# Q-projection row groups among the index heads, a bisection block counted by ScalarE, and earlier x and attention loads

## The diff under test

- Of the q projection, the row groups 0 to 3 are computed between the dots of the index heads, in PSUM banks 6 and 7, copied by ScalarE into the first 2048 columns of `R2` and stored from there. The projection stage keeps 28 prompt row groups and four sample groups, its loops unrolled.
- The index dots use three pairs of PSUM banks instead of four. The rectified heads go to four buffers instead of two, so ScalarE may be up to four units ahead of VectorE.
- In the bisection ScalarE counts block 2 (384 columns) with a second Sign pass; VectorE counts five blocks. The steps go with all 32 events of the stage, the sample groups included.
- x and the index weights are loaded behind the first two constants instead of behind all. The row scales are computed for tiles 0 to 3 first, then for the rest; ScalarE copies both halves of the transposes of tiles 4 to 8.
- The wait for `wsel` moves behind the first page transposes. The page copies of ScalarE and VectorE wait until the early groups are stored.
- The gated attention is loaded in three parts, two of them during the scan.

```diff
-        relu = [WK[:, 1024 * n:1024 * n + 1024] for n in range(2)]
+        relu = [WK[:, 1024 * n:1024 * n + 1024] for n in range(4)]
+        early = [R2[:, 512 * n:512 * n + 512] for n in range(4)]
...
+        EARLY = 4
+        EVENTS = [(a, t) for a in range(4) for t in range(NT + 1) if a or t >= EARLY]
+        STEPS = []
+        for n, counts in zip(BLOCKS, ((2, 2, 2, 2), (2, 1, 2, 1), (1, 1, 1, 1), (1, 1, 1, 1), (0, 1, 0, 1), (0, 0, 0, 0))):
+            for count in counts:
+                STEPS.append((STEPS[-1][1] if STEPS else 0, (STEPS[-1][1] if STEPS else 0) + count))
+        STEPS.append((STEPS[-1][1], KT * EARLY))
+        ENDS = [[t for t in range(EARLY) if a < KT * (t + 1) <= b] for a, b in STEPS]
...
 # SyncE
-                for dst, src in loads:
+                loads = [loads[0], loads[-1]] + loads[1:-1]
+                for n, (dst, src) in enumerate(loads):
+                    if n == 2:
+                        for t in range(NT + 1):
+                            x_t = ...
+                            sp.dma_start(xt[0:rows(t), t, :], x_t).then_inc(s_x[t], 16)
+                        sp.dma_start(Wq[:, :, 0:NIDX - H], w_v[:, :, C_QI:C_QI + NIDX - H]).then_inc(s_w[0], 16)
...
+                    sp.dma_start(dst, src).then_inc(s_first if n < 2 else s_const, 16)
...
+                for t in range(EARLY):
+                    sp.wait_ge(s_early_out, t + 1)
+                    sp.dma_start(proj[0, t * P:(t + 1) * P, :], early[t]).then_inc(s_early_stored, 16)
...
 # TensorE
+                def early_steps(a, b):
+                    for t, k in (divmod(n, KT) for n in range(a, b)):
+                        if k == 0 and t >= 2:
+                            pe.wait_ge(s_early_out, t - 1)
+                        ins = pe.matmul(ps[:, 6 + t % 2, :], hT[:, k, t * P:t * P + P], W[:, 1, k, :], start=(k == 0), stop=(k == KT - 1))
+                        if k == KT - 1:
+                            ins.then_inc(s_early, 1)
+                pe.wait_ge(s_w[1], 16)
                 for u in range(0, NU, 2):
                     n, h = UNITS[u]
-                    if u >= 4:
-                        pe.wait_ge(s_relu, u - 2)
+                    if u >= 2:
+                        pe.wait_ge(s_relu, u - 1)
...
-                            ins = pe.matmul(ps[:, 2 * ((u + e) % 4) + c // 512, 0:w], QIT[rws, h // 2, n * P:(n + 1) * P],
+                            ins = pe.matmul(ps[:, 2 * ((u + e) % 3) + c // 512, 0:w], QIT[rws, h // 2, n * P:(n + 1) * P],
...
+                    early_steps(*STEPS[u // 2])
+                early_steps(*STEPS[NU // 2])
...
-                pe.wait_ge(s_wsel, 2)
                 for u in range(4):
                     page_transposes(u)
+                    if u == 0:
+                        pe.wait_ge(s_wsel, 2)
+                        pe.wait_ge(s_early_out, EARLY)
...
 # ScalarE
+                def early_evac(t):
+                    act.wait_ge(s_early, t + 1)
+                    nc.scalar.copy(early[t], ps[:, 6 + t % 2, :]).then_inc(s_early_out, 1)
...
                 for u, (n, h) in enumerate(UNITS):
...
+                    if u % 2 == 1 and u >= 3:
+                        for t in ENDS[(u - 3) // 2]:
+                            early_evac(t)
                     act.wait_ge(s_dot, u + 1)
-                    if u >= 2:
-                        act.wait_ge(s_scores, u - 1)
+                    if u >= 4:
+                        act.wait_ge(s_scores, u - 3)
...
+                act.wait_ge(s_early_stored, 16 * EARLY)
...
+                for n, (a, t) in enumerate(EVENTS):
...
+                    act.wait_ge(s_mid, n + 1)
+                    nc.scalar.activation(sjunk, SS, ACT.Sign, bias=nmid[0:NS, 6:7], accum_out=cnt[0:NS, 6:7]).then_inc(s_signs, 1)
+                    nc.scalar.activation(junk[:, offs[FIRST_SEL]:offs[FIRST_SEL + 1]], SC[:, offs[FIRST_SEL]:offs[FIRST_SEL + 1]],
+                                         ACT.Sign, bias=nmid[:, 0:1], accum_out=cnt[:, 0:1]).then_inc(s_signs, 1)
...
 # VectorE
+                row_scales(0, 0, 4)
+                for t in range(4):
+                    normalise(t)
+                    if t:
+                        dve.wait_ge(s_xT, t)
+                        V.tensor_copy(hT[:, 4:8, (t - 1) * P:t * P], ps[:, 2 * t - 1, :].rearrange("p (k r) -> p k r", k=4)).then_inc(s_hB, 1)
...
+                row_scales(1, 4, NT + 1)
+                for t in range(4, NT + 1):
+                    normalise(t)
+                dve.wait_ge(s_const, 16 * 16)
...
+                dve.wait_ge(s_early_stored, 16 * EARLY)
                 dve.wait_ge(s_wi_in, 2 * 16)
...
-                        for k, n in enumerate(BLOCKS):
+                        for k, n in list(enumerate(BLOCKS))[1:]:
...
-                        dve.wait_ge(s_signs, j * 16 + q + 1)
+                        dve.wait_ge(s_signs, j * 32 + 2 * q + 2)
...
 # SyncE, in the scan
+                    if n == 4:
+                        for par in range(2):
+                            sp.wait_ge(s_att_stored[par], 64)
+                        sp.wait_ge(s_chunk_T, 4)
+                        sp.dma_start(attT[:, :, P:4 * P], atts[:, :, P:4 * P]).then_inc(s_att_in[1], 16)
+                    if n == 7:
+                        sp.wait_ge(s_chunk_T, 8)
+                        sp.dma_start(attT[:, :, 4 * P:SEQ], atts[:, :, 4 * P:SEQ]).then_inc(s_att_in[2], 16)
```

More of the change, by code:

```diff
@@ L342, in build @@
         s_const = sem("s_const")
+        s_first = sem("s_first")
+        s_hC = sem("s_hC")
         s_x = [sem(f"s_x{t}") for t in range(NT + 1)]
@@ L378, in build @@
         s_proj = sem("s_proj")
+        s_early = sem("s_early")
+        s_early_out = sem("s_early_out")
+        s_early_stored = sem("s_early_stored")
         s_stage_stored = [sem(f"s_stage_stored{n}") for n in range(3)]
@@ L458, in quad @@
             return [NS // 2 * (k // 4) + 4 * j + k % 4 for j in range(4)]
+        EARLY = 4
+        EVENTS = [(a, t) for a in range(4) for t in range(NT + 1) if a or t >= EARLY]
+        STORES = [1 + len(range(n, len(EVENTS), 3)) for n in range(3)]
+        STEPS = []
[4 more added lines that the diff above has]
+        ENDS = [[t for t in range(EARLY) if a < KT * (t + 1) <= b] for a, b in STEPS]
         QBANK = (4, 6, 7, 7, 7, 7, 7, 7)
@@ L519, in _ @@
                     sp.dma_start(ptab[:, g:g + 1], src).then_inc(s_const, 16)
[L520 to L523, removed]
                 sp.dma_start(Wq[:, :, NIDX - H:NIDX], w_v[:, :, C_DT:C_DT + H]).then_inc(s_wsm, 16)
@@ L542, in _ @@
                 sp.dma_start(scn, i["state_conv"][0].rearrange("b w c -> (b w) c")).then_inc(s_carried, 16)
[L543 to L553, removed]
+                for n, (a, t) in enumerate(EVENTS):
+                    sp.wait_ge(s_bank, n + 4)
+                    sp.dma_start(proj[a, t * P:t * P + rows(t), :], stage[n % 3][0:rows(t), :]).then_inc(s_stage_stored[n % 3], 16)
+                    if t == NT:
+                        sp.wait_ge(s_proj, n + 1)
+                        c = (1024, 1536, C_X, C_X + 512)[a]
+                        sp.dma_start(W[:, (a + 1) % 2], w_v[:, :, c:c + 512]).then_inc(s_w[(a + 1) % 2], 16)
                 sp.wait_ge(s_slots_T, 1)
                 for n in range(3):
-                    sp.wait_ge(s_stage_stored[n], 16 * 13)
+                    sp.wait_ge(s_stage_stored[n], 16 * STORES[n])
+                sp.wait_ge(s_early_stored, 16 * EARLY)
                 q_tiles, k_tiles = (proj[a, 0:SEQ, :].rearrange("(t p) n -> p t n", p=P) for a in range(2))
@@ L576, in _ @@
                 for t in range(NT + 1):
-                    n = 36 + t
+                    n = len(EVENTS) + t
                     sp.wait_ge(s_bank, n + 4)
@@ L593, in _ @@
                 for n in range(3):
-                    sp.wait_ge(s_stage_stored[n], 16 * 16)
+                    sp.wait_ge(s_stage_stored[n], 16 * (STORES[n] + 3))
                 for n in range(2):
@@ L637, in _ @@
             def _(pe):
[L638 to L643, removed]
+                pe.wait_ge(s_first, 32)
                 for t in range(NT + 1):
                     m, pair = rows(t), 2 * (t % 4)
-                    if t == 3:
-                        pe.wait_ge(s_bias_tables, 2)
                     pe.wait_ge(s_xn, t + 1)
@@ L650, in _ @@
                         pe.wait_ge(s_hA, t - 3)
-                        pe.wait_ge(s_hB, t - 3)
+                        pe.wait_ge(s_hB, min(4, t - 3))
+                    if t == NT:
+                        pe.wait_ge(s_hC, 1)
                     for k in range(KT):
@@ L656, in _ @@
                 pe.wait_ge(s_hA, NT + 1)
-                pe.wait_ge(s_hB, NT + 1)
+                pe.wait_ge(s_hC, NT - 3)
+                pe.wait_ge(s_const, 16 * 16)
+                pe.matmul(ps[0:H, 6, 0:384], relb[:, :], hots[:, 0:384], start=True, stop=True)
+                for t in range(TD):
```

(154 more changed lines are left out.)

8 lines of the change are left out of this document (3 added, 5 removed).

## The computation

```python
h = rmsnorm(x, g_pre)
q, k, v, ga, qi, ki, wi, z, xbc, dt = split_proj(h @ w_in)
# index scores, causal within the prompt:
dots = einsum('bthd,bsd->bths', qi, ki_all) * D_IDX ** -0.5
scores = einsum('bths,bth->bts', relu(dots), wi)
_, sel = lax.top_k(scores, n_top)            # n_top = 256
att = attend_selected(q, k[sel], v[sel], ...)
...
out = concatenate([att * silu(ga), ssm], -1) @ w_out
y = x + rmsnorm(out, g_post)
```

## The kernel as it stood

| | before |
|---|---|
| median of 3 runs | 1166.12 us (1164.26 to 1167.73) |
| profiled execution, its own time | 1157.84 us |
| span in the profile | 1156.0 us |
| PE busy | 1001.7 us, 87% |
| DVE busy | 789.0 us, 68% |
| ACT busy | 466.4 us, 40% |
| POOL busy | 262.0 us, 23% |
| HBM | 103.23 MB read, 24.35 MB written |

### Profiler output for the unedited kernel

One profiled execution on the slowest core, in us unless ns is written; L12 is line 12 of the kernel. 1 busy time (PEld: TensorE's weight loads), 2 busy tenths in 40 slices (PEclk: granted clock), 3 DMA queues, 4 the chain that ended last, 5 costly groups with the idle time before them and its releaser, 6 DMA issues. The chain is left out here.

```text
span 1156.0 us, 13690 instructions
## 1 busy us (share of the span) xinstructions
PE 1001.7 (87%) x4687; PEld 536.2 (46%) x4687; DVE 789.0 (68%) x1614; ACT 466.4 (40%) x786; POOL 262.0 (23%) x271
## 2 busy tenths in 40 slices
PE   1899666899999999899999965778887998799997
PEld 0677323344444444444444543445565553554442
DVE  1612685589888889988997528998987674733222
ACT  4212672346666565224554525655663120300000
POOL 0000000000000000004423347976651776000000
PEclk9999898999999999899999976899999999779999
DMA  8200302300313030206001457755458766532210
GB/s 278 83 5 4 147 1 95 128 28 36 113 37 112 37 111 37 85 7 241 38 20 46 133 157 222 224 163 143 131 153 271 218 207 177 221 105 73 75 49 31
DMA packets 66692, 128.40 MB, mean 111 GB/s; under 512 B 10356, under 2 KB 27180, under 8 KB 66116
## 3 DMA queue, kind: packets, MB, share of 16 engines
q1 hardware_dynamic: 55108, 85.31, 21.8%
q0 software_dynamic: 11520, 42.29, 12.4%
HBM read 103.23 MB, written 24.35 MB: 110 GB/s over the span
## 5 line engine op out<-in xcount | busy, mean ns | idle before, releaser
L794 PE MATMUL ps<-WA,hT 128*128 128x512 f32 x512 | 222.5, 597 | 0.2 <-ACTq L1013 0.2
L1277 DVE TENSOR_SCALAR_CACHE_REDUCE R<-scores,bracket 128x384 f16<-128x384 f32 (+2 forms) x192 | 169.0, 943 | 1.1
L794 PEld LDWEIGHTS ps<-WA,hT 128*128 128x128 f32 x512 | 97.5, 191 | 122.5 <-issue 122.2
L622 POOL TENSOR_TENSOR WK<-WK,pt 128x512 f16<-128x512 f16 x32 | 48.1, 1515 | 381.6 <-DVE WK L1321 381.6
L1031 ACT ACTIVATE XB<-XB,bracket 32x4100 f16<-32x4100 f32 x32 | 118.6, 3707 | 0.0
L845 PE MATMUL ps<-hT,WA 128*128 128x512 f32 x256 | 115.3, 606 | 0.0
L845 PEld LDWEIGHTS ps<-hT,WA 128*128 128x128 f32 x256 | 48.5, 194 | 58.9 <-issue 58.7
L1627 POOL DMA_INDIRECT hT<-in_cache_v,row_index x64 | 64.9, 1015 | 28.8 <-PE ps L1744 14.1
L1627 POOL DMA_INDIRECT hT<-in_cache_k,row_index x64 | 67.9, 1061 | 10.7 <-issue 9.2
L2295 DVE TENSOR_SCALAR rope_sb<-rope_sb 128x1 f32<-128x1 f32 (+2 forms) x11 | 1.7, 153 | 96.3 <-ACT R L2061 94.9
L685 PE MATMUL ps<-WA,hT 128*128 128x296 f32 x256 | 65.0, 413 | 0.4 <-ACT hT L950 0.4
(11 more groups left out here) (383 smaller groups left out, 1711.7 us busy)
## 6 DMA issues: line engine op xcount, KB each, us to landing
WA<-in_w_in SPq DMA_DIRECT2D x7, 2048.0 KB, 8.7
XB<-in_x_prompt SPq DMA_DIRECT2D x16, 512.0 KB, 7.3
out_proj<-QIT SPq DMA_DIRECT2D x32, 256.0 KB, 2.0
QIT<-out_proj SPq DMA_DIRECT2D x32, 256.0 KB, 4.0
XB<-out_proj SPq DMA_DIRECT2D x6, 1024.0 KB, 9.8
xbc_t<-R SPq DMA_DIRECT2D x8, 528.0 KB, 3.0
out_y_prompt<-R SPq DMA_DIRECT2D x8, 512.0 KB, 2.8
XB<-xbc_t SPq DMA_DIRECT2D x1, 2560.0 KB, 12.1
```

The lines of the kernel that those rows point to most:

```text
L622: nc.gpsimd.tensor_tensor(OBV[par][:, 1, :, :].rearrange("p c (b t) -> p c b t", t=TD), OB[par].rearrange("p c (b t) -> p c b t", t=TD), p ...
L794: ins = pe.matmul(ps[0:m, t % 3, :], hT[:, k, t * P:t * P + m], W[:, buf, k, :], start=(k == 0), stop=(k == KT - 1))
L1277: V.tensor_scalar(junk[:, offs[n]:offs[n] + L], SC[:, offs[n]:offs[n] + L], mid[:, k:k + 1], None, ALU.is_ge, ALU.add, accum_out=cnt[:, k: ...
```

## Forecast, written ahead of the run

TensorE was taken to bound the projection stage and index blocks 2 and 3, VectorE the later blocks; -27.6 + 3 + 6 - 10 - 1 = about -30 us, from 1166.1 to 1136 us, range 1125 to 1148.

## Timing with the edit

Run time went down by 1.4%.

The changed kernel takes 1150.63 us (median of 4 runs, 1148.99 to 1151.84) against 1166.92 us before; the ratio is 0.9862, 95% interval 0.9828 to 0.9896, so it is 16 us faster. The profiled execution took 1151.84 us, its span is 1150.0 us. Single executions scatter by several microseconds (the kernel before: 1160.32 to 1175.1 us in 7 runs on one chip), and the profiled execution of before was one of the shortest. So the parts are compared by stage, with a second trace of each kernel from the experiments.

A forecast was written before the change was run, and what follows sets the result against it.

The forecast's parts named there:

- Projection stage: Projection stage, where TensorE never waits: four row groups of 6.9 us leave it, minus 27.6 us; the bisection follows.
- The choice of keys starts later: Behind the bisection: its last step hangs on the sample event, choice about 6 us later against TensorE, about 3 us showing.
- The start: Kernel start: x ahead of sixteen constant loads and row scales from four tiles bring the index projection about 10 us earlier.
- The index heads: Among the index heads: the early groups reappear, the last eight k steps hide behind VectorE's reductions, about 6 us growth.
- Blocks 2 and 3: Index heads, blocks 2 and 3: take 14 k steps, TensorE becomes the limit, the stage grows about 6 us.
- Blocks 4 to 7: Index heads, later blocks: stay with VectorE, which four rectified buffers help; no size of their own.
- The strongest way to the other side: Dots with three bank pairs drain slowly, index stage +30 us, page copies slip, start undone: about 1172 us; slower, chance 0.02.
- Attention loads: Attention loads at the end: gain perhaps 1 us.
- the 20 us that the sum gave them: Early row groups: 20 us forecast; the sum has -27.6 us in the projection stage and +6 us among the heads.

## Looking back

### Why the prediction was wrong

The forecast was 1136 us, 30 us faster; measured were 1150.63 us, 16 us faster. The main cause of what was measured: taking four row groups out of the projection stage made it 27 us shorter, and putting the same matmuls among the index heads made those 17 us longer, so most of the move was paid back. The new start saves another 9 us. Point by point, with the means of two traces of each kernel:

- **Projection stage, forecast -27.6 us: right.** 26.8 us less (from 236.89 and 234.91 to 208.29 and 209.99 us). The matmuls kept their distance of 0.431 us, and the bisection, with ScalarE counting one block more, never held TensorE up.
- **The choice of keys starts later, forecast +3 us: the start was right, the cost isn't shown.** The choice starts 5.9 us later against TensorE, as forecast, but TensorE's wait for it stayed the same (2.1 and 3.8 us before, 2.3 and 2.8 us after). The two stages behind it, x/B/C and z, became 2.0 us longer, though not by this: over eight traces of six kernels they took 210.9 to 213.9 us where the choice started 3.3 us ahead of the first x/B/C matmul, and 210.9 to 213.1 us where it started 2.6 us behind it.
- **The start, forecast -10 us: nearly right.** 8.9 us less to the first index dot. The index projection itself begins 8.7 us earlier in both pairs of traces; what its first tiles take after that scatters with the granted clock. Over all six traces with the new start the first dot comes 7.1 us earlier in the mean (113.7 to 117.7 us).
- **The index heads, forecast +6 us: the step that failed; +17.1 us** (58.7 to 75.8 us from the first dot to the end of VectorE's reductions). The trace before already left no room for 6 us: 24 woven k steps of 0.86 us are 20.6 us of work, and all of TensorE's waits among the heads were 9.6 us, so some 11 us at least had to show up to the last dot, where 18.5 us did. The step had two errors.
  - *Blocks 2 and 3.* I counted on TensorE having idle time that would take in half of the 14 woven k steps. They cost 11.0 us (12.4 to 23.4 us), nearly their full 14 x 0.86 = 12.0 us. Before, a pair of heads took 1.4 to 1.7 us there, of which 0.92 to 1.13 us were dots; TensorE's waits of 0.3 to 0.6 us were each shorter than one step. With six of these steps moved away, the two blocks fell to 18.5 us.
  - *Blocks 4 to 7.* I wrote that they stay with VectorE and that four rectified buffers help. They grew by 7.5 us (34.4 to 41.9 us) up to the last dot, and VectorE, which stood idle for 5 us between its first and its last sum before, then did for 22 us: it was no longer the limit. In blocks 4 and 5 (4.0 us of it) the woven steps leave TensorE no pause. In blocks 6 and 7 (3.5 us) the three pairs of PSUM banks do the harm: the dots of two heads (1.99 us) and ScalarE's evacuation of the first of them (1.11 us of waiting) no longer overlap, so a pair of block 7 takes 3.10 us, where it took about 2.5 us before. The four buffers alone, with four bank pairs and no woven work, gained 0.9 us (57.80 against 58.7 us).
- **What woven steps cost depends on where they stand.** With one step after every pair of heads, six steps moved from blocks 2 and 3 to blocks 6 and 7, the heads took 71.04 us instead of 75.8: the moved steps fit into the waits for banks, and blocks 6 and 7 took 22.4 us with eight steps as with two. The kernel took 1139.92 us instead of 1150.3 to 1150.6, of which these 4.8 us explain half.
- **The strongest way to the other side**, slow draining of the dots with three bank pairs, was real, but the woven matmuls, which the forecast counted as part of the harm, held it back. With three pairs and no woven work the heads took 84.08 us at a granted clock of 0.50 for 53.5 us, and the kernel 1183.28 us; with four pairs and no woven work 57.80 us and 1155.32 us. So with three pairs the heads were shorter with the woven matmuls (75.8 us) than without them.
- **Attention loads, forecast -1 us: nothing.** With the loads put back behind the scan the kernel took 1149.98 us, and 1150.28 us with them in it.
- **Not foreseen:** the sample scores became 2.9 us shorter. The prompt attention, whose code is the same, was 4.9 us longer in the mean of two traces. Single executions differ by nearly as much there (190.2 and 194.3 us before), but all six traces with the new code took longer (194.5 to 200.1 us), also the two without the early groups (194.5 and 197.3 us). An effect of the change is possible but not shown. The scatter is also why the sum by stages (13 us faster) and the medians (16 us) differ.

Without the woven groups the kernel with all the rest of the change took 1155.32 us. By the medians they are worth about 5 us, by the stages 10 us, not the 20 us that the sum gave them; that is most of the missing part of the forecast.

### What to carry to other kernels

Work moved into an engine's idle time is free only in the slots where that engine waits for something else. Set the work against the sum of the waits first (here 20.6 us against 9.6 us), then read the waits unit by unit, and put each piece where a wait of its size stands (here 1.0 to 1.1 us per pair in the long blocks, for steps of 0.86 us). Count what the moved work takes besides time: two PSUM banks for its sums turned a four-deep rotation into a three-deep one, and that alone, without work between, cost 28 us, most of it, by the estimate of some 19 us, because TensorE stayed at its low clock.

### What the runs showed of the hardware

A TensorE that pauses a little in every round can stay at the low clock. With three bank pairs it worked 1.65 us and paused 0.57 us, later 2.93 and 0.89 us, and the granted clock was 0.50, the 1.2 GHz level, for 53.5 us; it rose only at 171 us, ahead of the eighteenth of the 24 pairs of heads. The pauses alone don't settle it. With four bank pairs and the same dots TensorE also entered the heads at the low clock; it worked there for 8.5 us with one pause of 0.72 us, and from 127 us on the clock was 1.00, though pauses of 0.2 to 0.9 us went on (the windows of that kernel, columns as above):

```profile
117.00:127.00 10.00, 8.55 (x26) 3.56 (x26) 5.23 (x9) 4.89 (x13) 0.09 (x1) 0.56 1.01 401
127.00:163.00 36.00, 28.48 (x136) 11.49 (x136) 32.75 (x35) 29.08 (x37) 0.00 (x0) 1.00 0.01 2
```

With three bank pairs and one woven k step of 0.86 us per pair of heads the mean granted clock among the heads was 0.96, and these heads, with 32 k steps more to do (24 between the pairs, eight behind the last), were 13 us shorter (71.04 against 84.08 us).

The Trainium skill, page "TensorE: Matmul & The Clock Gate", section "A second HAM failure mode: psum-queue depth-cycling", tells of a kernel whose rotation through PSUM banks made TensorE idle briefly between groups of matmuls, so that its clock went back and forth between the two levels. The traces agree only in part: such pauses went with the lower clock with three bank pairs, but there the clock stayed low for 53.5 us instead of going back and forth, and with four bank pairs it stayed high through pauses of 0.2 to 0.9 us.
